# A hybrid decoder layer on eight cores: block copies issued by ScalarE, and tables, old-state copies and one gate at other places in the order

**Trace summary.** How to read it: one execution, slowest core, us unless ns; L and a number is a source line. 1 busy time by engine, 2 the same in 40 slices (tenths; PEclk the granted TensorE clock), 3 DMA queues, 4 the chain that set the end, 5 groups by cost and what they waited for, 6 DMA issues and landing times.

```text
span 981.5 us, 17285 instructions; the slowest of 8 cores (969.5 to 981.5 us)
## 1 busy us (share of the span) xinstructions
PE 819.0 (83%) x5134; PEld 474.6 (48%) x5134; DVE 493.3 (50%) x883; ACT 407.1 (41%) x846; POOL 410.2 (42%) x464
## 2 busy tenths in 40 slices
PE   0747577968759959988999987999989999999955
PEld 0425244735445535544655544656445566555623
DVE  4756964996045242454596363696363630432031
ACT  3144454354235240556560546550655531443122
POOL 4045634563283220437560537550537512214144
PEclk9957878979898889999999999999999999999977
DMA  7999988998874594335753336662344755556621
GB/s 192 178 190 171 139 204 239 200 220 233 205 257 145 178 235 155 124 134 190 246 187 118 130 129 225 215 212 94 133 139 165 239 199 192 210 182 227 221 86 65
DMA packets 28185, 176.79 MB, mean 180 GB/s; under 512 B 4512, under 2 KB 5792, under 8 KB 9760
## 3 DMA queue, kind: packets, MB, share of 16 engines
q1 hardware_dynamic: 20800, 139.70, 41.7%
q0 software_dynamic: 7296, 35.98, 20.9%
HBM read 176.00 MB, written 32.90 MB: 213 GB/s over the span
## 4 chain that ended last, share of the span: by engine, by line
PE 56%; DVE 14%; DMA 13%; issue 8%; POOL 6%; ACT 3%; DVEq 0%; POOLq 0%; ACTq 0%; SPq 0%
PE ps L727 21%; PE ps L712 17%; PE ps L738 4%; PE ps L545 3%; DMA ring<-scr_up 3%; DVE ff L1167 3%; DMA xbuf<-xin 3%; DMA ring<-w_down 3%; DMA ring<-scr_dn 2%; DMA wi<-w_in 2%; PE ps L553 2%; PE ps L692 2%; DVE rot L1148 2%; PE ps L518 2%; POOL accP L508 2%
## 5 line engine op out<-in xcount | busy, mean ns | idle before, releaser
L727 PE MATMUL ps<-h1T,ring 128*128 128x384 bf16 (+1 forms) x1536 | 252.0, 321 | 18.8 <-DMA ring<-scr_dn 11.8
L712 PE MATMUL ps<-rot,ring 128*128 128x384 bf16 (+1 forms) x1440 | 239.3, 324 | 15.3 <-DMA ring<-scr_up 7.9
L727 PEld LDWEIGHTS ps<-h1T,ring 128*128 128x128 bf16 x1536 | 149.1, 99 | 119.1 <-issue 36.1
L712 PEld LDWEIGHTS ps<-rot,ring 128*128 128x128 bf16 x1440 | 141.4, 99 | 110.3 <-issue 28.4
L1162 DVE TENSOR_TENSOR h1T<-hr 128x384 bf16<-128x384 bf16 (+1 forms) x192 | 102.5, 546 | 138.5 <-ACT hr L898 137.5
L508 POOL TENSOR_TENSOR accB<-accB,sq 128x384 f32<-128x384 f32 (+1 forms) x42 | 41.6, 990 | 244.8 <-ACT sq L766 243.8
L898 ACT ACTIVATE hr<-ps 128x384 bf16<-128x384 f32 (+1 forms) x192 | 89.1, 469 | 107.5 <-PE ps L712 89.6
L508 POOL TENSOR_TENSOR accP<-accP,sq 128x384 f32<-128x384 f32 (+1 forms) x102 | 104.7, 1026 | 29.0 <-ACT sq L766 25.2
L738 PE MATMUL ps<-rot,ring 128*128 128x384 bf16 (+1 forms) x384 | 72.3, 327 | 17.0 <-ACT rot L920 16.2
L692 PE MATMUL ps<-catT,ring 128*128 128x384 bf16 (+1 forms) x352 | 67.1, 342 | 16.0 <-DVE catT L1136 9.9
L1255 POOL TENSOR_TENSOR ff<-ff,th 128x384 f32<-128x384 f32 (+1 forms) x40 | 37.9, 951 | 71.3 <-DVE th L1173 71.0
(11 more groups left out here) (148 smaller groups left out, 999.6 us busy)
## 6 DMA issues: line engine op xcount, KB each, us to landing
ring<-scr_dn SPq DMA_DIRECT2D x42, 1024.0 KB, 5.9
ring<-scr_up SPq DMA_DIRECT2D x40, 1024.0 KB, 6.1
ring<-scr_gate SPq DMA_DIRECT2D x12, 1024.0 KB, 4.9
ring<-scr_out SPq DMA_DIRECT2D x9, 1024.0 KB, 5.5
xbuf<-xin SPq DMA_DIRECT2D x5, 1536.0 KB, 8.9
ring<-w_down POOLq DMA_DIRECT2D x6, 1024.0 KB, 15.6
scr_dn<-ring SPq DMA_DIRECT2D x6, 1024.0 KB, 9.8
y<-ff POOLq DMA_DIRECT2D x16, 384.0 KB, 6.7
```

The source lines that it names most:

```text
L712: last = e.matmul(ps[:, mlp_bank((kind, g, i)), 0:M], lhsT=buf[:, k * 512 + (i % 4) * 128:k * 512 + (i % 4) * 128 + 128], rhs=rot_of(g, M) ...
L727: last = e.matmul(ps[:, bank, 0:M], lhsT=buf[:, k * 128:(k + 1) * 128], rhs=h1T[:, k, 0:M], start=(k == 0), stop=(k == 31))
```

**Timings so far.**

| | us |
|---|---|
| time, median of 3 runs | 982.47 (980.88 to 982.99) |
| profiled execution: time | 983.11 |
| its span on the slowest core (969.5 to 981.5 over the cores) | 981.5 |
| TensorE busy (PE) | 819.0 (83%) |
| VectorE / ScalarE / GpSimd busy | 493.3 / 407.1 / 410.2 |
| PE busy in 430 to 560 us (a middle group) | 122.93 of 130 |
| PE busy in 300 to 430 us | 114.00 of 130 |
| PE busy in 900 to 940 us / 940 to 982 us | 40.00 of 40 / 19.51 of 42 |

**Computes.**

```python
h = rmsnorm(x, g_pre_mix)
proj = h @ w_in                       # q (8 heads of 64), k and v (2 heads), u (512)
q, k = rope(q, pos), rope(k, pos)     # sine and cosine tables from pos
attn = sink_attention(q, k_all, v_all, window 128)   # samples: k_all = old state + new k
pooled = pool_mix(u_ext, pos, pool_w, pool_scale)
mix = concat(rmsnorm(attn), rmsnorm(pooled)) @ w_out
x = x + rmsnorm(mix)
ff = square(relu(rmsnorm(x) @ w_up)) @ w_down        # 1024 -> 4096 -> 1024
x = x + rmsnorm(ff)
x = x + sigmoid(x @ w_ple_gate + b) * (pe @ w_ple)
return x, k_all[-128:], v_all[-128:], u_ext[-15:]    # the new states
```

**Modification.** ScalarE's queue, instead of SyncE's, issues the copies of cast blocks to memory, at the second event of a block instead of the first, and it issues three of the first loads. The sine and cosine tables stand as events `tbs` and `tbc` in the order instead of ahead of it, and group 0's rope tables at a time of their own. The copies of old state (`old`) go from a planned 273.5 to 790, and the gate of group 4 (`gt4`) from 124 to 191 behind the start of that group's second part, which by `s5` and `dn5` is behind group 5's down; group 5's embedding input gets a buffer of its own, `peT5`, and is loaded before `fe` of group 5. Many other paces change by a few units. Both halves of the first input (`d_x0`) have to land before the second block of w_in is loaded.

```diff
 PACE = {   # groups 3 to 5, first part; PACE0 (groups 0 to 2) is changed likewise
-    "tab": 0.0, "xs": 0.0, "xs_step": 0.89, ... "q": 17.0, "q_step": 4.58, ... "m5": 123.5, "m6": 124.5,
+    "tab": 16.0, "xs": 0.0, "xs_step": 0.88, ... "q": 20.0, "q_step": 3.44, ... "m5": 117.5, "m6": 142.5,
...
 TIME = {
-    ... "old": 273.5, ... "period": 128.0, ... "us4": 1.09, "dn4": 37.5, ... "gt4": 124.0, "gs4": 3.09, "s5": 88.0, "us5": 1.23, "dn5": 62.5, "ds5": 3.94, "x35": 106.9, "gt5": 122.5, "gs5": 1.59,
+    ... "tbs": 13.1, "tbc": 13.2, "tab0": 13.9, "old": 790.0, ... "period": 129.0, ... "us4": 0.93, "dn4": 34.0, ... "gt4": 191.0, "gs4": 1.13, "s5": 87.0, "us5": 1.02, "dn5": 62.5, "ds5": 2.35, "x35": 102.9, "gt5": 118.5, "gs5": 1.35,
...
+    peT5 = at("peT5", [128, 2 * W], BF16, o_pt)
...
         @block.scalar
-            for f, k, tab in (("sin", 6, sinO), ("cos", 10, cosO)):
-                e.wait_ge(s_tabv.sem, s_tabv.at[k])
-                e.activation(out=tab[:], in_=kq[:, 0:146], func=AF.Sin).then_inc(s_tabs.sem, 1)
+            e.dma_start(out=invf_t[:], in_=invf[:, :]).then_inc(d_c["invf"].sem, 16)
+            e.dma_start(out=ang[:, 0:146], in_=pos.partition_broadcast(128)).then_inc(d_c["pos"].sem, 16)
+            load_x0(e, 1)
...
+                if i % 4 == 1 and (kind, g, i // 4) in blocks and is_cast((kind, g, i // 4)):
+                    j = blocks.index((kind, g, i // 4))
+                    e.wait_ge(d_cast[place[j]].sem, d_cast[place[j]].at[j])
+                    e.dma_start(out=scr[kind][i // 4, :, :], in_=ring[place[j]][:]).then_inc(d_cv[kind, i // 4].sem, 16)
+                if kind == "tbs":
+                    e.wait_ge(s_tabv.sem, s_tabv.at[6])
+                    e.activation(out=sinO[:], in_=kq[:, 0:146], func=AF.Sin).then_inc(s_tabs.sem, 1)
+                elif kind == "tbc":
+                    e.wait_ge(s_tabv.sem, s_tabv.at[10])
+                    e.activation(out=cosO[:], in_=kq[:, 0:146], func=AF.Sin).then_inc(s_tabs.sem, 1)
+                    e.activation(out=warm[:], in_=ones_f[:, 0:1], func=AF.Ln)
...
         @block.vector   # the four instructions ahead of the cosine move from before the loop to "tbc"
...
         @block.gpsimd
                 if c == 1:
+                    e.wait_ge(d_x0[0].sem, 16)
                     e.wait_ge(d_x0[1].sem, 16)
...
+                    if (kind, g, i) == ("fe", NG - 1, 0):
+                        e.wait_ge(s_x2.sem, s_x2.at[g, 7])
+                        e.wait_ge(d_pe.sem, d_pe.at[g - 1])
+                        load_pe(g)
...
-                    if i == 7 and g + 1 < NG:
+                    if i == 7 and g + 2 < NG:
                         e.wait_ge(s_ple.sem, s_ple.at[g, 7])
                         load_pe(g + 1)
...
         @block.sync
-            e.dma_start(out=invf_t[:], in_=invf[:, :]).then_inc(d_c["invf"].sem, 16)
-            e.dma_start(out=ang[:, 0:146], in_=pos.partition_broadcast(128)).then_inc(d_c["pos"].sem, 16)
-            for j in range(2):
-                part = slice(4 * j * NC[0], 4 * (j + 1) * NC[0])
-                e.dma_start(out=xbuf[0][:, part], in_=xin[:, part]).then_inc(d_x0[j].sem, 16)
+            load_x0(e, 0)
...
-                    if i % 4 == 0 and is_cast((kind, g, i // 4)):
-                        e.wait_ge(d_cast[place[j]].sem, d_cast[place[j]].at[j])
-                        e.dma_start(out=scr[kind][i // 4, :, :], in_=ring[place[j]][:]).then_inc(d_cv[kind, i // 4].sem, 16)
```

More of the change, by code:

```diff
@@ L56, in first_part @@
     n, nt = len(steps(a)), len(RT[a])
-    o = [(P["tab"], ("tab", a, 0)), (P["xm"], ("xm", a, 0)), (P["xm"] + 1, ("xr", a, 0)),
+    o = [(P["tab"] if a else TIME["tab0"], ("tab", a, 0)), (P["xm"], ("xm", a, 0)), (P["xm"] + 1, ("xr", a, 0)),
          (P["m2"], ("m2", a, 0)), (P["m2"] + 1, ("mr", a, 0)), (P["m5"], ("m5", a, 0)), (P["m5"] + 1, ("hr", a, 0)),
@@ L93 @@
 PACE = {
[3 rows of a table removed]
-    "ps": 53.0, "pa": 53.0, "pv_step": 6.49, "cmP": 57.5, "ctP": 57.8, "cmA": 68.0, "ctA": 72.3, "out": 72.0,
-    "out_step": 1.46, "oe": 77.6, "m2": 94.5, "m3": 94.0, "m3_step": 1.95, "m4": 98.6, "m5": 123.5, "m6": 124.5,
[3 rows of a table added]
+    "ps": 53.0, "pa": 52.5, "pv_step": 5.62, "cmP": 58.5, "ctP": 57.8, "cmA": 68.0, "ctA": 72.3, "out": 72.0,
+    "out_step": 1.46, "oe": 78.1, "m2": 93.5, "m3": 94.0, "m3_step": 1.81, "m4": 100.6, "m5": 117.5, "m6": 142.5,
 }
 PACE0 = {
[3 rows of a table removed]
-    "ps": 55.0, "pa": 56.0, "pv_step": 3.85, "cmP": 50.5, "ctP": 53.3, "cmA": 67.5, "ctA": 67.3, "out": 70.5,
-    "out_step": 1.27, "oe": 73.6, "m2": 84.0, "m3": 86.0, "m3_step": 1.7, "m4": 88.6, "m5": 109.5, "m6": 113.0,
[3 rows of a table added]
+    "ps": 55.0, "pa": 57.0, "pv_step": 3.85, "cmP": 50.5, "ctP": 53.3, "cmA": 67.5, "ctA": 66.8, "out": 70.5,
+    "out_step": 1.27, "oe": 73.6, "m2": 84.5, "m3": 86.0, "m3_step": 1.95, "m4": 89.6, "m5": 109.5, "m6": 113.0,
 }
 TIME = {
[6 rows of a table removed]
[6 rows of a table added]
 }
@@ L120, in order @@
     o += [(T["cm"] + 9 * j, ("cm", 0, j)) for j in range(4)]
-    o += [(T[k], (k, 0, 0)) for k in ("wpl", "wpp", "so", "old", "esk", "pwp")]
+    o += [(T[k], (k, 0, 0)) for k in ("wpl", "wpp", "so", "old", "esk", "pwp", "tbs", "tbc")]
     o += second_part(0, T["up0"], T["us0"], T["dn0"], T["ds0"], T["x30"], T["gt0"], T["gs0"])
@@ L497, in block_done, with load_x0 @@
             e.wait_ge(d_cv[k, b].sem, 16)
+    def load_x0(e, j):
+        part = slice(4 * j * NC[0], 4 * (j + 1) * NC[0])
+        e.dma_start(out=xbuf[0][:, part], in_=xin[:, part]).then_inc(d_x0[j].sem, 16)
     def add_sq(e, ev, n):
@@ L748, in _ @@
                         last = e.matmul(ps[:, mlp_bank(("ple", g, i)), 0:M], lhsT=wp[:, k, i * 128:(i + 1) * 128],
-                                        rhs=peT[:, k * M:(k + 1) * M], start=(k == 0), stop=(k == 1))
+                                        rhs=(peT5 if g == NG - 1 else peT)[:, k * M:(k + 1) * M], start=(k == 0), stop=(k == 1))
                     last.then_inc(s_ple.sem, 1)
@@ L775, in _ @@
                 ev = (kind, g, i)
-                if kind == "esk":
+                if i % 4 == 1 and (kind, g, i // 4) in blocks and is_cast((kind, g, i // 4)):
[9 more added lines that the diff above has]
+                    e.activation(out=warm[:], in_=ones_f[:, 0:1], func=AF.Ln)
+                elif kind == "esk":
                     e.wait_ge(d_c["sink"].sem, 16)
@@ L971, in _ @@
             e.tensor_scalar(out=K, in0=A, scalar1=-PI, scalar2=PI, op0=ALU.max, op1=ALU.min).then_inc(s_tabv.sem, 1)
[L972 to L979, removed]
             for kind, g, i in ORDER:
                 N, M = NC[g], NR[g]
-                if kind == "tab":
+                if kind == "tbc":
+                    e.wait_ge(s_tabs.sem, s_tabs.at["sin"])
+                    e.tensor_scalar(out=K, in0=A, scalar1=PI / 2, scalar2=None, op0=ALU.add).then_inc(s_tabv.sem, 1)
+                    e.wait_ge(s_tabv.sem, s_tabv.at[7])
+                    e.tensor_scalar(out=A, in0=K, scalar1=PI, scalar2=2 * PI, op0=ALU.is_gt, op1=ALU.mult).then_inc(s_tabv.sem, 1)
+                    e.wait_ge(s_tabv.sem, s_tabv.at[8])
+                    e.tensor_tensor(out=K, in0=K, in1=A, op=ALU.subtract).then_inc(s_tabv.sem, 1)
+                    e.wait_ge(s_tabv.sem, s_tabv.at[9])
+                    e.tensor_scalar(out=K, in0=K, scalar1=-PI, scalar2=PI, op0=ALU.max, op1=ALU.min).then_inc(s_tabv.sem, 1)
+                elif kind == "tab":
                     e.wait_ge(s_tabs.sem, s_tabs.at["cos"])
@@ L1178, in load_pe @@
             def load_pe(g):
-                e.dma_start(out=peT[:, 0:2 * NR[g]], in_=pein[:, EOFF[g]:EOFF[g] + 2 * NR[g]]).then_inc(d_pe.sem, 16)
+                e.dma_start(out=(peT5 if g == NG - 1 else peT)[:, 0:2 * NR[g]], in_=pein[:, EOFF[g]:EOFF[g] + 2 * NR[g]]).then_inc(d_pe.sem, 16)
             e.memset(ones_f[:], 1.0).then_inc(s_init.sem, 1)
```

**Outcome.** Run time went down by 0.89%.

| | us |
|---|---|
| time after, median | 972.94 |
| ratio to before, 95% interval | 0.9911 (0.9884 to 0.9938) |
| profiled execution after: time | 971.03 |
| its span on the slowest core (957.4 to 969.5 over the cores) | 969.5 |
| TensorE busy (PE) | 816.7 (84%) |

The change takes 0.9% off, some 8.7 us of 983. The times of this document are medians over all executions of a kernel, but in some of them the cores of one die ran slower, so what a change is worth is taken from the ratio, which compares the other executions with those of the kernel before run beside them.

A forecast was written before the change was run, and what follows sets the result against it. TensorE was taken to bound the kernel where weights stream steadily, along with its waits at the start, in group 1 and in the tail. 982.5 - 5.5 - 8 - 1 is 968; forecast 969 us, range 959 to 980.

The forecast's parts named there:

- the gate: Tail: group 4's gate fills TensorE's hole after group 5's down, 13.4 us earlier, 8 lost to GpSimd; net 5.5 us gained.
- old state: Group 1: its two copies no longer stand ahead of w_down's fetches, where TensorE's longest wait is 9.4 us; 8 us gained.
- the start: Start: squares no longer wait for the sine tables, but the load of w_in follows right behind; 1 us gained.
- ScalarE's copies: ScalarE's queue: issuing the copies of cast blocks there was put at nothing, with several us of doubt.
- the moved paces: Middle groups: their changed paces were put at nothing, with several us of doubt.
- strongest counter-case: ScalarE, held at each of 16 copies until the cast lands, delays evictions, some 17 us; time 985 us; chance of slower 0.10.
- about a block of slack: Group 5's down: old state's copies, moved to 790, fall among fetches there, which have about a block of slack.

**Why the prediction was right, and what it had wrong inside.**

The measured time, 972.9 us, was forecast as 969 with a range from 959 to 980, as 5.5 us from the gate, 8 from old state, 1 from the start, and nothing from ScalarE's copies and the moved paces. That the total held is partly luck: old state gained more than was forecast, and ScalarE's copies lost 14.6 us that were not in the sum at all.

- **Main cause.** The time fell because the copies of old state no longer stand ahead of the weight fetches of group 1's down, and because the gate of group 4 fills idle time of TensorE in the tail; ScalarE's copies, which name the change, gave more than half of that back. Alone on the kernel before, moving old state gave 1.47% (968.3 us), moving the gate with the other times of the last two groups' second parts 0.64% (975.6 us), and putting the copies on ScalarE's queue cost 1.48% (1001.3 us), each against the kernel before run beside it (983.3 us for the first two, 985.3 for the third). These add up to 0.63% gained; the whole change measured 0.89%. The 0.26% left for the moved tables and paces, if the parts add, is no more than the noise of each part (0.25 to 0.4%), so nothing is shown for them.
- **The gate** was right, with its mechanism: group 4's gate moved behind group 5's down, into a stretch in which TensorE had little to do, was to gain 13.4 us and to lose 8 of them to GpSimd, which then adds for two groups at once. On the median core group 5's down came 15.2 us sooner after its up with the gate moved alone, and the stretch from the end of down to the end grew by 7.4. There GpSimd's additions for two groups now alternate: in the changed kernel group 5's residual is in after 17.8 us instead of 9.79, and GpSimd works in 15.1 of the 17.8, the issues of y included; that it alone holds the tail back was not tried. By the timed runs the gate is worth 6.3 us (3.8 to 8.8), where 5.5 were forecast (13.4 less 8, rounded up).
- **Old state** was right in mechanism and too small. The two copies of old state stood ahead of the fetches of w_down's blocks on SyncE's queue, and the forecast took TensorE's one wait of 9.4 us for such a block and discounted it to 8. With only these copies moved, the time fell 14.5 us (10.8 to 18.1); 10.4 us of it can be placed, the hole between group 1's up and down (8.9 us to 0.6) and a shorter down (67.0 to 64.9). The shorter down is what the forecast left out: behind the wait TensorE's granted clock was 0.50, 1.2 GHz of 2.4, and down's first 40 products took 8.04 us, against 6.66 at 1.00 with the copies moved. Put back into the changed kernel, the copies cost 1.0%, some 10 us. One step here held by its place in the order alone: among the fetches of group 5's down, the forecast said, the copies would do no harm, since a fetch there has about a block of slack. In the changed kernel they stand behind the last of those fetches. Where they did fall among them, in the changed kernel with the gate put back early, TensorE waited 7.0 us for the next block and that down took 50.0 us instead of 41.8.
- **ScalarE's copies** were the step that failed: the forecast put their issue from ScalarE's queue at nothing, with several us of doubt. By the ratios they cost 14.6 us alone, and taken out of the changed kernel they gave 14.4 (961.6 us, ratio 0.9765 instead of 0.9911). The forecast named this danger as its strongest counter-case, at 17 us, with ScalarE held at each of the 16 copies until a cast has landed. That happens at two copies of w_down's blocks, for 7.1 us in all, but only after the start of group 0's down, where the kernel is already 10 us late. What the trace shows before that is the reverse: the copies wait for ScalarE. SyncE, which has no arithmetic ahead of a copy, issued the first copy of a w_up block at 91.9 us; ScalarE comes to it at 135.9 us, behind the arithmetic ordered ahead of it. The memory under that block is the third group's input. Its load, which had waited only for TensorE's last product from the block, now waits for the copy to land, and goes at 150.6 us instead of 141.5; ScalarE then waited 14.6 us for the input (7.2 before, on the slowest cores), and the refills of the ring waited for later copies (18.7 to 29.7 us of GpSimd's waits on them a core, 0 to 10.8 with SyncE's). How the loss divides between the late input and the late refills was not tried apart. With the copies on SyncE group 0 took 88.1 to 91.5 us from the start of its up to the start of its down in four kernels, with ScalarE 100.0 to 103.7 in four others.
- **The start** was close to nothing, where 1 us was forecast: on the median core the first projection began 3.4 us sooner, but the last product of u ended only 0.4 us sooner, and group 0's up began at 133.0 us instead of 132.8.
- **The moved paces** of the middle groups moved little, as forecast: from group 1's down to group 5's up 467.2 us, against 469.0 with old state alone moved and the old paces.

The Trainium skill, on its page "DMA: Bandwidth & Descriptors", section "Issuing engines are not separate DMA queues", says that starting DMAs from several engines saves only the sequencer's time to start them. The trace agrees as far as it goes: one issue took 0.33 us on ScalarE and 0.32 to 0.68 on SyncE, so little was to be saved. The loss comes from where the issue stands in the engine's own sequence.

The Trainium skill, on the same page in "Queues, rings and completion order", says that each DMA engine takes the descriptors of a ring in their order. The rows are as that order would have them: the fetch of w_down issued at 345.57 us behind old state landed after 22.8 us in the kernel before, where the median fetch of such a block took 5.9, and without old state ahead of them the five fetches from 340.59 us on took 4.8 (median).

**What to carry to other kernels.**

A transfer that frees a buffer belongs on a queue whose engine can reach it when its data lands; on a compute engine, as here, it waits for the arithmetic ordered ahead of it, and everything that needs the buffer waits too. Look for bulk copies that nothing needs soon in front of fetches on the same queue: here the fetch behind them paid for their time, and behind the last fetch that TensorE was about to need no wait for them was seen. A change made of several moves is worth taking apart: here one part alone lost 1.5%, and the changed kernel without it is the fastest measured (961.6 us).

**What the runs showed of the hardware.**

The same pair of 960 KB copies between two places in memory took very different times to land: 17.9 and 20.4 us when issued at 341 us among weight fetches (kernel before), 12.8 and 17.2 with three fetches behind them in group 5's down (changed kernel with the gate put back early), and 8.3 and 9.6 behind the last weight fetch, late in group 5's down (kernel before with only these copies moved). How much of that is other traffic and how much their place in the queue was not tried apart.

Two waits of TensorE cost more than their length. After the wait of 9.44 us in group 1 the granted clock was 0.50 (1.2 GHz of 2.4) from 364 to 370 us, and after the wait of 7.0 us in group 5's down, in the changed kernel with the gate put back early, it was 0.50 from 928 to 935 us. The 40 products behind the first wait took 8.04 us, and 6.66 where there was no wait and the clock was 1.00.
